# Expert rows of a PEER layer: u rows of 28 split columns first, four whole columns late, two limits on gathers under way

## The diff under test

Before, columns 0 to 7 are gathered whole and first; then come all u gathers of columns 8 to 31, then all v gathers. After it, columns 28 to 31 are the whole ones. The u gathers of columns 0 to 27 come first, then the v gathers, with one whole column behind each four of the first 16. Until the first u gather of the second choice (gather 16), 8 gathers may be under way, and 19 after it. TensorE takes the columns in the order of `USED_IN`. The experts are taken from the candidates in groups with three operations a group, and no longer one operation a column. `choose(1)` comes directly after `dot(0)`. The weights are computed in two parts: `read_gelus` (the zero test and gelu times gate), and a dot later `spread_group` (v indices and the spread weights). The places of the rows in SBUF change with the order.

```diff
-MERGED = 8
-GATHERS = [("uv", j) for j in range(MERGED)]
-GATHERS += [(table, j) for table in ("u", "v") for j in range(MERGED, COLS)]
-
-PICKED = [0, 1, 2] + list(range(GROUP, COLS + 1, GROUP))
+WHOLE = range(COLS - 4, COLS)
+SPLIT_COLS = range(COLS - len(WHOLE))
+GATHERS = [("u", j) for j in SPLIT_COLS]
+for _i, _j in enumerate(WHOLE):
+    GATHERS += [("v", j) for j in range(4 * _i, 4 * _i + 4)] + [("uv", _j)]
+GATHERS += [("v", j) for j in range(4 * len(WHOLE), len(SPLIT_COLS))]
+
+USED_IN = [*range(12), 28, 29, *range(12, 20), 30, 31, *range(20, 28)]
+PICKED = [0, 1, 8, 16, 24, 28, 32]
...
+UNDER_WAY = 8
 DONE_SEMS = 19
+SECOND = GATHERS.index(("u", TOPK))
+
+def must_have_landed(n):
+
+    return n - (UNDER_WAY if n < SECOND else DONE_SEMS)
...
-                if n >= DONE_SEMS:
-                    landed(pool, *GATHERS[n - DONE_SEMS])
+                if must_have_landed(n) >= 0:
+                    landed(pool, *GATHERS[must_have_landed(n)])
...
-                    for k in range(group.start, group.stop):
-                        step.on(dve.scalar_tensor_tensor(match[:, k, 0:n], iota_cand[:, 0:n], best_at[:, half, k:k + 1],
-                                                         cand_id[:, half, 0:n], ALU.is_equal, ALU.mult,
-                                                         accum_out=expert[:, half, k:k + 1]))
-                    settle()
+                    these = match[:, group, 0:n]
+                    shape = [P, last - first, n]
+                    chain(dve.tensor_tensor(these, iota_cand[:, 0:n].unsqueeze(1).broadcast_to(shape),
+                                            best_at[:, half, group].unsqueeze(2).broadcast_to(shape), ALU.is_equal))
+                    chain(dve.tensor_tensor(these, these, cand_id[:, half, 0:n].unsqueeze(1).broadcast_to(shape), ALU.mult))
+                    chain(dve.tensor_reduce(expert[:, half, group], these, AX, ALU.add))
...
             dot(0)
+            choose(1)
             dot(1)
-            choose(1)
-            dot_group(0, skipped=2)
-            finish_gates(0)
-            finish_gates(1)
-            for m in range(1, len(SPANS)):
-                dot_group(m, m - 1)
-            weigh_group(len(SPANS) - 1)
+            dot(2)
+            gate_inverses()
+            dot(3)
+            gate_products()
+            for m in range(1, SPAN_OF[WHOLE[0]]):
+                for j in range(*SPANS[m]):
+                    dot(j)
+                    if j == SPANS[m][0] + 1:
+                        read_gelus(m - 1)
+                    elif j == SPANS[m][0] + 2:
+                        spread_group(m - 1)
+            read_gelus(SPAN_OF[WHOLE[0]] - 1)
+            spread_group(SPAN_OF[WHOLE[0]] - 1)
+            for m in range(SPAN_OF[WHOLE[0]], len(SPANS)):
+                for j in range(*SPANS[m]):
+                    dot(j)
+                read_gelus(m)
+                spread_group(m)
```

More of the change, by code:

```diff
@@ L92 @@
 SPAN_OF = {j: m for m, (first, last) in enumerate(SPANS) for j in range(first, last)}
-MERGED = 8
-GATHERS = [("uv", j) for j in range(MERGED)]
-GATHERS += [(table, j) for table in ("u", "v") for j in range(MERGED, COLS)]
-PICKED = [0, 1, 2] + list(range(GROUP, COLS + 1, GROUP))
+WHOLE = range(COLS - 4, COLS)
[5 more added lines that the diff above has]
+USED_IN = [*range(12), 28, 29, *range(12, 20), 30, 31, *range(20, 28)]
+assert sorted(USED_IN) == list(range(COLS))
+PICKED = [0, 1, 8, 16, 24, 28, 32]
 EXPERTS = NKEY * NKEY
@@ L103 @@
 GSLOTS = FIRST_SLOTS + WSLOTS
+UNDER_WAY = 8
 DONE_SEMS = 19
+SECOND = GATHERS.index(("u", TOPK))
+def must_have_landed(n):
+    return n - (UNDER_WAY if n < SECOND else DONE_SEMS)
 SPARE = 9
[L110 to L120, removed]
+U_HOMES = list(range(FIRST_SLOTS)) + list(range(GSLOTS, GSLOTS + SPARE)) + list(range(FIRST_SLOTS, GSLOTS))
+V_OWN = 15
+V_AFTER_U = [None] * V_OWN + [*range(7, 13), *range(17, 21), *range(25, 28)]
+assert len(V_AFTER_U) == len(SPLIT_COLS)
+WHOLE_SLOTS = [4, 5, 6, 7]
+WHOLE_AFTER_U = [max(j for j in SPLIT_COLS if U_HOMES[j % len(U_HOMES)] == slot) for slot in WHOLE_SLOTS]
 AHEAD = 4
@@ L277, in hybrid_layer @@
         expert, gate = take(2, TOPK), take(2, TOPK)
+        stage_rows = take(2, D)
         match = junk[:, 0:TOPK * NCAND].rearrange("p (k c) -> p k c", k=TOPK)
@@ L284, in hybrid_layer @@
         acts = sb("acts", [P, COLS])
+        gated = sb("gated", [P, COLS])
         spread = k_memt.rearrange("p c t -> p (c t)").rearrange("p (j t) -> p j t", t=OWN)
@@ L292, in hybrid_layer, with whole_row @@
         u_homes = [place[:, 0:D] for place in gathered] + unsplit + [mem_rows[:, 0, :], gained_four, h_four]
-        v_homes = [gathered[j][:, D:2 * D] if h is None else u_homes[U_HOMES[h]] for j, h in enumerate(V_HOMES)]
+        v_homes = [gathered[slot][:, D:2 * D] for slot in (*range(8, GSLOTS), *range(FIRST_SLOTS))]
+        v_homes += [stage_rows[:, 0, :], stage_rows[:, 1, :], key_room[:, 0:D], key_room[:, D:2 * D]]
+        v_homes += [x_rows[:, 1, :], normed[:, 1, :], junk[:]]
+        assert len(v_homes) == V_OWN
+        v_homes += [u_homes[U_HOMES[j % len(U_HOMES)]] for j in V_AFTER_U[V_OWN:]]
+        def whole_row(j):
+            return gathered[WHOLE_SLOTS[WHOLE.index(j)]]
         x_rep = bank(5, 2)
@@ L367, in landed @@
         def landed(engine, table, j):
-            round_, left = divmod(GATHERS.index((table if j >= MERGED else "uv", j)), DONE_SEMS)
+            round_, left = divmod(GATHERS.index(("uv" if j in WHOLE else table, j)), DONE_SEMS)
             engine.wait_ge(gather_done[left], 16 * (round_ + 1))
@@ L459, in _ @@
             for n, (table, j) in enumerate(GATHERS):
-                if table in ("u", "uv"):
+                if j in PICKED and table != "v":
+                    pool.wait_ge(experts_ready, PICKED.index(j) + 1)
+                if table == "u":
                     home, before = U_HOMES[j % len(U_HOMES)], j - len(U_HOMES)
-                    if j in PICKED:
-                        pool.wait_ge(experts_ready, PICKED.index(j) + 1)
                     if home == GSLOTS + SPARE - 2:
@@ L469, in _ @@
                         pool.wait_ge(dots_done, before + 1)
-                else:
[L471 to L475, removed]
-                if n >= DONE_SEMS:
-                    landed(pool, *GATHERS[n - DONE_SEMS])
-                picked = expert_i[:, j // TOPK, j % TOPK:j % TOPK + 1].bitcast(U32)
[L479 to L484, removed]
+                    elif FIRST_SLOTS <= home < GSLOTS:
+                        pool.wait_ge(w_used, NW - WSLOTS + home - FIRST_SLOTS + 1)
+                elif table == "v":
+                    if V_AFTER_U[j] is not None:
+                        pool.wait_ge(dots_done, V_AFTER_U[j] + 1)
+                    pool.wait_ge(v_picked, SPAN_OF[j] + 1)
+                else:
+                    pool.wait_ge(dots_done, WHOLE_AFTER_U[WHOLE.index(j)] + 1)
+                if must_have_landed(n) >= 0:
+                    landed(pool, *GATHERS[must_have_landed(n)])
+                picked = expert_i[:, j // TOPK, j % TOPK:j % TOPK + 1].bitcast(U32)
+                if table == "u":
                     pool.indirect_dma_start(
@@ L488, in _ @@
                     ).then_inc(gather_done[n % DONE_SEMS], 16)
+                elif table == "uv":
+                    pool.indirect_dma_start(
+                        out=gathered[WHOLE_SLOTS[WHOLE.index(j)]], out_offset=None, in_=uv_rows,
+                        in_offset=bass.IndirectOffsetOnAxis(ap=picked, axis=0),
+                    ).then_inc(gather_done[n % DONE_SEMS], 16)
                 else:
-                    pool.wait_ge(v_picked, SPAN_OF[j] - SPAN_OF[MERGED] + 1)
                     pool.indirect_dma_start(
@@ L828, in _ @@
             peer_scores(1)
-            for j in range(COLS):
+            for j in USED_IN:
                 pe.wait_ge(spread_ready, SPAN_OF[j] + 1)
                 landed(pe, "v", j)
+                row = whole_row(j)[:, D:2 * D] if j in WHOLE else v_homes[j]
                 for q in range(QUADS):
-                    if j == COLS - 1 and q == QUADS // 2:
+                    if j == USED_IN[-1] and q == QUADS // 2:
                         ins.then_inc(v_used, 1)
                     ins = pe.matmul(ps[q * OWN:(q + 1) * OWN, EXPERT_BANK, 0:FQ], spread[:, j, :],
-                                    v_homes[j][:, q * FQ:(q + 1) * FQ], start=(j == 0), stop=(j == COLS - 1))
+                                    row[:, q * FQ:(q + 1) * FQ], start=(j == USED_IN[0]), stop=(j == USED_IN[-1]))
                 ins.then_inc(v_used, 1)
@@ L1425, in take_experts @@
                     group = slice(first % TOPK, first % TOPK + last - first)
-                    for k in range(group.start, group.stop):
-                        step.on(dve.scalar_tensor_tensor(match[:, k, 0:n], iota_cand[:, 0:n], best_at[:, half, k:k + 1],
-                                                         cand_id[:, half, 0:n], ALU.is_equal, ALU.mult,
```

(41 more changed lines are left out.)

## The computation

```python
best_s, best_pos = lax.top_k(cand_s, PEER_TOPK)
experts = jnp.take_along_axis(cand_i, best_pos, axis=-1)
g = jax.nn.softmax(best_s, axis=-1)
ue = jnp.take(u, experts, axis=0)
ve = jnp.take(v, experts, axis=0)
act = jax.nn.gelu(jnp.einsum('td,thkd->thk', xc, ue).astype(jnp.float32), approximate=False)
y = jnp.einsum('thk,thkd->td', (g * act).astype(ve.dtype), ve)
```

## Where the time went without the edit

| what | before |
|---|---|
| time, median of 3 runs | 216.06 us (215.53 to 216.68) |
| time of the profiled execution | 217.56 us |
| its span, slowest core of the page | 215.2 us |
| VectorE busy | 126.6 us (59%) |
| TensorE busy | 132.7 us (62%) |
| GpSimd busy | 61.3 us (29%) |
| chain that ended last, DMA's share | 53% |
| HBM over the span | 328 GB/s |

### Profiler output for the unedited kernel

How to read it: one execution, slowest core, us unless ns; L and a number is a source line. 1 busy time by engine, 2 the same in 40 slices (tenths; PEclk the granted TensorE clock), 3 DMA queues, 4 the chain that set the end, 5 groups by cost and what they waited for, 6 DMA issues and landing times.

```text
span 215.2 us, 3931 instructions; the slowest of 8 cores (211.5 to 215.4 us)
## 1 busy us (share of the span) xinstructions
PE 132.7 (62%) x1504; PEld 94.7 (44%) x1504; DVE 126.6 (59%) x444; ACT 65.8 (31%) x165; POOL 61.3 (29%) x77
## 2 busy tenths in 40 slices
PE   5799979999999998788683450025300000166873
PEld 4699869888868785685352220012100000011220
DVE  0199876648884534621239859998867798800001
ACT  2673287667863652211323240120000000100000
POOL 5000008000000000000006777775555566571000
PEclk9999999999999999999999575558755555575799
DMA  5999999999999999999999999999999999999811
GB/s 141 260 329 330 333 319 327 340 334 332 344 335 329 324 329 337 329 338 297 315 341 337 341 321 326 309 318 327 338 336 317 311 343 328 336 301 335 278 77 30
DMA packets 13873, 66.01 MB, mean 307 GB/s; under 512 B 2750, under 2 KB 3006, under 8 KB 8736
## 3 DMA queue, kind: packets, MB, share of 16 engines
q1 hardware_dynamic: 5696, 37.00, 52.5%
q0 software_dynamic: 8064, 28.72, 40.6%
q10 hardware_dynamic: 96, 0.07, 0.1%
HBM read 70.48 MB, written 0.13 MB: 328 GB/s over the span
## 4 chain that ended last, share of the span: by engine, by line
DMA 53%; PE 19%; DVE 7%; POOL 7%; ACT 5%; issue 5%; SPq 2%; DVEq 0%; POOLq 0%; ACTq 0%
DMA spare_room<-uv_rows,weighed_i 21%; DMA room<-weights 18%; DMA room<-uv_rows,expert_i 13%; PE ps L510 8%; PE ps L522 3%; POOL room L480 3%; POOL spare_room L485 3%; ACT w_hi L904 3%; PE ps L601 2%; PE ps L535 1%; PE ps L583 1%; SPq L402 1%; PE ps L624 1%; PE ps L668 1%; ACT room L883 1%
## 5 line engine op out<-in xcount | busy, mean ns | idle before, releaser
L837 PE MATMUL ps<-room,k_memt 128*32 128x256 f32 x192 | 18.3, 493 | 55.9 <-DMA room<-uv_rows,weighed_i 36.8
L837 PEld LDWEIGHTS ps<-room,k_memt 128*32 128x32 f32 x192 | 6.0, 131 | 68.0 <-issue 47.3
L480 POOL DMA_INDIRECT room<-uv_rows,expert_i x8 | 7.7, 968 | 77.6 <-DVE expert_i L1450 75.0
L1482 DVE SCALAR_TENSOR_TENSOR room<-room,ps 128x1024 f32<-128x1024 f32 x20 | 24.0, 1220 | 5.0 <-DMA room<-uv_rows,expert_i 4.8
L492 POOL DMA_INDIRECT room<-uv_rows,weighed_i x16 | 15.8, 990 | 9.7 <-issue 3.6
L601 PE MATMUL ps<-room,turned 128*32 128x256 f32 x192 | 13.3, 424 | 8.3 <-DMA room<-weights 8.1
L1151 DVE TENSOR_TENSOR ring_lo<-room,w_hi 128x2048 fp32r<-128x2048 f32 x6 | 13.7, 2289 | 5.0 <-ACT w_hi L904 5.0
L1099 ACT ACTIVATE acts<-dots,root_of 128x4 f32<-128x4 f32 (+1 forms) x9 | 2.7, 297 | 43.6 <-DVE room L1482 24.4
L1528 DVE TENSOR_TENSOR mem_rows<-mem_rows,ps 64x256 f32<-64x256 f32 x1 | 0.4, 411 | 24.2 <-PE ps L837 24.2
L522 PE MATMUL ps<-stage,x_room 128*128 128x256 f32 x64 | 14.2, 381 | 0.0
L522 PEld LDWEIGHTS ps<-stage,x_room 128*128 128x128 f32 x64 | 12.1, 190 | 2.0 <-issue 0.4
(11 more groups left out here) (247 smaller groups left out, 295.1 us busy)
## 6 DMA issues: line engine op xcount, KB each, us to landing
room<-weights SPq DMA_DIRECT2D x31, 1024.0 KB, 17.3
room<-first_weights SPq DMA_DIRECT2D x2, 512.0 KB, 9.4
mem_rows<-mem SPq DMA_DIRECT2D x1, 1024.0 KB, 24.9
stage<-keys SPq DMA_DIRECT2D x1, 1024.0 KB, 9.8
x_room<-first_x SPq DMA_DIRECT2D x1, 608.0 KB, 6.2
x_room<-late_x SPq DMA_DIRECT2D x1, 512.0 KB, 7.4
room<-uv_rows,expert_i POOLq DMA_INDIRECT x20, 30.1
room<-uv_rows,weighed_i POOLq DMA_INDIRECT x16, 23.6
```

Of the source, the lines that this page charges most:

```text
L480: pool.indirect_dma_start(out=gathered[home], out_offset=None, in_=uv_rows, in_offset=bass.IndirectOffsetOnAxis(ap=picked, axis=0),).then_ ...
L837: ins = pe.matmul(ps[q * OWN:(q + 1) * OWN, EXPERT_BANK, 0:FQ], spread[:, j, :], v_homes[j][:, q * FQ:(q + 1) * FQ], start=(j == 0), stop= ...
L1482: dve.scalar_tensor_tensor(row, row, 1.0, x_rep, ALU.mult, ALU.mult, accum_out=dots[:, j:j + 1]).then_inc(dots_done, 1)
```

## Forecast, written ahead of the run

It took the kernel from 115 until about 205 us to be bound by the transfers of the expert rows: 216.1 - 2.5 (fewer bytes) + 0.7 (more gathers, shorter rows) = 214.3 us, range 211.3 to 217.0.

## Measured

Change in run time: +4.9%.

The kernel after takes 226.3 us (225.8 to 226.8, 4 runs), the kernel before 215.8 us (215.0 to 216.7, 4 runs). The ratio is 1.049, with a 95% interval of 1.041 to 1.057: 5% slower, outside the range given and on its other side.

The account below looks back on a forecast made before the run.

Parts of the forecast that it names:

- Bytes and transfers: Expert-row gathers: four more split columns skip v rows in 38% of cases, 0.80 MB less, 2.5 us at 320 GB/s.
- What lies behind the last landing: End of the kernel: behind the last landing at 211.55 us only some 4 us of work are left.
- The queue runs dry: Gather queue: it shouldn't run dry, as eight gathers under way are some 4 MB, 12 us of transfers.
- Slower short rows: Gathers: 3 MB now coming as short rows, at 303 to 317 GB/s against 321 to 346, cost about 0.7 us.
- strongest way to a slower kernel: Transfer phase: short rows hold it at 303 GB/s, 92 us for 27.9 MB, ending at 217.5 us; slower by over 0.5%: 0.15.

## Review

### Why the prediction was wrong

**Bytes and transfers: right.** It said that four more split columns save 0.8 MB (28.72 to 27.92) and that the phase of transfers gets some 2 us shorter. Measured are 27.86 MB. Each kernel has one die on which TensorE runs freely and one on which it is held (below). The cores of the free die end at 208.7 to 213.6 us, where those of the kernel before's free die ended at 213.0 to 215.4; that is one profiled execution of each. On the slow die, too, the transfers were done by about 208 us. The saving that was forecast came, but not on the cores that set the time.

**What lies behind the last landing: the step that failed.** It said that only some 4 us of work follow the last landing, that TensorE is mostly idle, and so that the time follows the bytes. In the kernel after, on one die, the v rows have landed by about 207 us, but 27 of 32 columns of v sums are still to be done, at some 0.43 us each: TensorE works 12 us behind the gathers. This backlog is the main cause of the loss. With the matmuls of the sums cut to a quarter of their length the kernel after came within 0.35% of the kernel before (ratio 1.0035, 0.9995 to 1.007), where unchanged it was 1.049 of it (1.039 by the medians on another chip); the same cut in the kernel before gained nothing (ratio 1.0002).

**Idle was read as free.** On one die TensorE was not idle for want of work: from 181 to 204 us, while GpSimd issues gathers, it gets one matmul record through every 2.9 us. When GpSimd was made to pause for 4 us, TensorE was back at full pace 2.9 us after the last issue, with the transfers still full. What holds it, and why on one die, stays open. The kernel before had this hold as well, but it summed eight whole columns by 167 us, had 17 columns left at 205 us and finished them as the last rows landed. The prediction was built on the rows of one core, and that core was on the die without the hold. Rows of a core of the other die, from the same trace, show single matmul records 1.5 to 2.2 us apart.

**Which part of the change did it.** VectorE's new choice and weights alone made no difference (217.6 against 218.2 us). Taking the whole columns last for the sums alone, in the kernel before, cost some 2 us of 10. The rest is put down to the gathers' order: no v row is asked for before 158 us, so all 32 columns are summed late, where eight were done by 167 us. That is by subtraction; no run moved the gathers alone.

**The queue runs dry: wrong, but not what ends the kernel.** It said that 8 gathers under way keep the transfers full. On the held die the second choice of experts began only at 135.1 to 138.0 us, because TensorE's last query matmuls were held (120 to 135 us on core 3). It began as late on the held die of the kernel before (136.3 to 140.8 us), but there 12.6 MB of gathers were ready ahead of it. Now it was only the 16 gathers of the first choice, 8.4 MB, and they were issued and landed: on two of the die's four cores the DMA share fell to 0.62 and 0.67 for 10 us. The other two kept 0.93 and 0.96 and still ended at 219.8 and 219.9 us, and the last gather was issued at 198.5 to 200.4 us, no later than on the held die before (196.6 to 202.7 us). The limit of 8 itself hardly ever made GpSimd wait (0.3 us on core 3). With GpSimd waiting for the second choice's scores this early hold went, and the kernel took 224.1 us (222.0 in its fastest execution) against 219.6. So a loss is left without the late choice; that part of the loss goes through it is likely, but the unchanged kernel wasn't timed beside that one.

**Slower short rows: not seen.** The prediction's sum has 0.7 us for them, and its strongest way to a slower kernel was the whole phase at 303 GB/s (217.5 us; its terms, 121 + 92 + 4, give 217). From 150 to 200 us the eight cores moved 319 to 326 GB/s on average, and 315 to 328 in the kernel before.

### What to carry to other kernels

An engine that is idle in the profile may be held and not free: look at one core of each die, and at single instructions and the time between them, before work is moved behind an engine's idle time. In a kernel bound by transfers, sums that are spread along the landings cost nothing, and the same sums behind the last landing cost their full time: keep some of them early, as slack against whatever delays the engine. Before shortening a test edit, see from the records whether what is left out had run side by side with what stays.

### What the runs showed of the hardware

- TensorE can be held on the cores of one die while GpSimd issues gathers back to back (one in 1.2 to 1.3 us): matmul records come 0.7 to 3.6 us apart, mostly in steps of about 0.73 us (0.73, 1.45, 2.18, 2.91), at a granted clock of 0.50. It was there in each of the ten profiled executions, always on cores of one die alone (in one of them, late in the phase, on two of its four): die 1 in the profile of the kernel before, die 0 in that of the kernel after. Why one die, and through what, stays open: the other die's GpSimd issues nearly as densely (every 1.29 us on core 6, 1.26 on core 3), and its TensorE is free.
- It doesn't come with the first issue. In the kernel after 45 to 53 records of the v sums pass on each held core, with GpSimd issuing, before it sets in.
- It ends soon after GpSimd's last issue: 1.9 to 2.9 us in the pause made for it, on four cores; ScalarE got its semaphore at 135.05 us, 2.9 us after the issue that began at 131.26 and took 0.93 us. At the end of the gathers of the kernel after it took 3.6 to 6.0 us.
- During the hold a semaphore can come 15 us after the end of the matmul's record (120.1 and 135.0 us), so that the profile names "remote" or "another core or an unknown queue". Such a name in a program whose cores don't talk to each other is a sign to look for it.
- Four matmuls of 32 columns each, on four parts of the array, took the time of one: 0.43 us for a column of four as of one.
